# Transposed instead of multiplied squares, another order of projections, and another issuer of pages in a hybrid decoder step

## The diff under test

In the delta rule the transposes of four squares (E2, E4, the far factor NN and N2) are made by TensorE transposes of the square that was copied out, instead of by second products; a copy by ScalarE or VectorE then stands between the transpose and the product that reads it, and some copies move from VectorE to ScalarE. The projections come in the order K, K, Q, Q, V, V, and the first six K pages are issued while V is projected. All V pages are issued by SyncE, between the K pages, in the order in which TensorE frees their slots. The core of the diff:

```diff
...
-        R_PE = [0.5, 1, 2, 2.5, 3, 4, 5, 5.5, 6, 7, 8, 8.5, 9, 10, 11, 12, 13]
-        R_DVE = [1, 3, 4, 4.5, 5, 5.5, 6, 7, 8, 9, 9.5, 10, 11, 12, 13]
-        R_ACT = [1, 2, 4, 5, 5.5, 5.8, 6, 7, 9, 10, 11]
+        R_PE = [0.5, 1, 2, 2.5, 3, 4, 5, 5.2, 5.5, 5.8, 6, 6.5, 6.8, 7, 8, 8.5, 9, 9.5, 9.8, 10, 10.5, 10.8, 11, 12, 13]
+        R_DVE = [1, 3, 4, 4.5, 5, 5.5, 6, 7, 8, 9, 9.8, 10, 11, 12, 13]
+        R_ACT = [1, 2, 4, 5.2, 5.5, 6, 6.5, 7, 9, 9.5, 10.5, 11]
...
-                   for w, groups in ((w_kv, 4), (b_w_q[0], 2)) for n in range(groups) for h in range(2)]
+                   for w, groups in ((w_kv, (0, 1)), (b_w_q[0], (0, 1)), (w_kv, (2, 3))) for n in groups for h in range(2)]
...
-                if n % 2 and 3 <= n < 11:
+                if n in (3, 5):
                     out_kv((n - 3) // 2)
...
-            sp.wait_ge(kv_mm, 30)
...
+            sp.wait_ge(b_masks, 3)
...
@@ -650,17 +650,31 @@
                          2 * (n - KRING) + 2)
             def v_page(s, j):
-                page(cache_v, Vr[:, j], ld_vp[j], slice(NPG * s + j, NPG * s + j + 1))
-
-            sp.wait_ge(b_masks, 3)
-            k_pages(0, NPG)
+                page(cache_v, Vr[:, j], ld_vp[j], slice(NPG * s + j, NPG * s + j + 1), d_pv if s else None,
+                     (NPG + 1) * (s - 1) + j + 1)
+
+            def pages_of(s):
+                g = NPG * s + KRING
+                for k0, k1, v0 in ((g, g + 4, 0), (g + 4, g + 6, 4)):
+                    k_pages(k0, min(k1, NPG * NS))
+                    for j in range(v0, v0 + 4):
+                        v_page(s, j)
+                k_pages(g + 6, min(g + 8, NPG * NS))
+
+            k_pages(0, KRING)
+            out_kv(2)
+            out_kv(3)
+            sp.wait_ge(kv_mm, 30)
+            k_pages(KRING, NPG)
             for j in range(NPG):
                 v_page(0, j)
-            k_pages(NPG, NPG * (NS - 1) + 4)
+            k_pages(NPG, NPG + KRING)
+            for s in range(1, NS - 1):
+                pages_of(s)
             w_outB = b_w_out[0].rearrange("(k p) n -> p k n", p=P)
             sp.wait_ge(psc, 4 * (H - 2) + 4)
             sp.dma_start(woutB.raw[0], w_outB[:, :, 0:P]).then_inc(ld_wo[0], 16)
-            k_pages(NPG * (NS - 1) + 4, NPG * NS)
+            pages_of(NS - 1)
             sp.wait_ge(psc, 4 * H + 4)
...
                             last = tr(bk(0, u), sl(EE, u))
                     elif r == 5:
                         for u in range(4):
-                            mm(bk(0, u), sl(ET, u), sl(EE, u))
+                            last = mm(bk(0, u), sl(ET, u), sl(EE, u))
+                    elif r == 6:
+                        dve(4.5)
                         for u in range(4):
-                            last = mm(bk(3, u), sl(EE, u), sl(ET, u))
-                    elif r == 6:
+                            last = tr(bk(1, u), sl(AM_, u))
+                        last.then_inc(gpe[g], 1)
+                        dve(5)
                         for u in range(4):
-                            mm(bk(0, u), sl(E2, u), sl(PT, u))
+                            last = tr(bk(3, u), sl(E2, u))
+                        last.then_inc(gpe[g], 1)
                         for u in range(4):
-                            mm(bk(3, u), sl(E2T, u), sl(E2, u))
-                        pe.wait_ge(gdv[g], len(R_DVE) * c + upto(R_DVE, 5.5))
+                            last = mm(bk(0, u), sl(E2, u), sl(PT, u))
+                        last.then_inc(gpe[g], 1)
+                        dve(5.5)
+                        act(5.5)
                         for u in range(4):
-                            last = mm(bk(2, u), sl(E2, u), sl(E2T, u))
+                            last = mm(bk(2, u), sl(E2T, u), sl(E2, u))
                     elif r == 7:
+                        act(6)
                         for u in range(4):
-                            mm(bk(0, u), sl(E4, u), sl(PT, u))
-                        pe.wait_ge(gac[g], len(R_ACT) * c + upto(R_ACT, 6))
+                            last = tr(bk(3, u), sl(E4, u))
+                        last.then_inc(gpe[g], 1)
+                        dve(6)
+                        for u in range(4):
+                            last = mm(bk(0, u), sl(E4, u), sl(PT, u))
+                        last.then_inc(gpe[g], 1)
+                        if c and not sample:
+                            for u in range(4):
+                                mm(bk(2, u), sl(KHT, u), S[:, 4 * g + u, :])
+                        act(6.5)
                         for u in range(4):
                             last = mm(bk(1, u), sl(E4T, u), sl(E4, u))
+                        last.then_inc(gpe[g], 1)
...
+                                last.then_inc(s_dec, 1)
                         elif c:
                             for u in range(4):
-                                mm(bk(2, u), sl(KHT, u), S[:, 4 * g + u, :])
-                            for u in range(4):
-                                last = mm(bk(3, u), raw(0, u), S[:, 4 * g + u, :])
+                                mm(bk(3, u), raw(0, u), S[:, 4 * g + u, :])
+                        return
                     elif r == 8:
                         for u in range(4):
                             last = mm(bk(0, u), sl(E8, u), sl(PT, u))
                     elif r == 9:
-                        for u in range(4):
-                            mm(bk(1, u), sl(PT, u), sl(RR, u))
                         for u in range(4):
                             last = mm(bk(2, u), sl(RR, u), sl(PT, u))
                         last.then_inc(gpe[g], 1)
@@ -1052,18 +1075,28 @@
...
                     elif r == 10:
+                        dve(9)
                         for u in range(4):
-                            mm(bk(3, u), sl(NTT, u), sl(Z1, u))
+                            last = tr(bk(1, u), sl(NTT, u))
+                        last.then_inc(gpe[g], 1)
+                        act(9)
                         for u in range(4):
-                            mm(bk(0, u), sl(NTT, u), sl(NN, u))
+                            last = mm(bk(3, u), sl(NTT, u), sl(Z1, u))
+                        last.then_inc(gpe[g], 1)
+                        act(9.5)
                         for u in range(4):
-                            last = mm(bk(1, u), sl(NN, u), sl(NTT, u))
+                            last = mm(bk(0, u), sl(NN, u), sl(NTT, u))
                     elif r == 11:
+                        dve(10)
                         for u in range(4):
-                            mm(bk(0, u), sl(N2, u), sl(N2T, u))
-                        pe.wait_ge(gdv[g], len(R_DVE) * c + upto(R_DVE, 10))
+                            last = tr(bk(1, u), sl(N2T, u))
+                        last.then_inc(gpe[g], 1)
                         for u in range(4):
                             last = mm(bk(2, u), sl(N2T, u), sl(Z2, u))
+                        last.then_inc(gpe[g], 1)
+                        act(10.5)
+                        for u in range(4):
+                            last = mm(bk(0, u), sl(N2, u), sl(N2T, u))
...
-                        if n in (0, 1, 4) and h and t > 1:
-                            kv_turn(5 * (n if n < 2 else n - 2) + t - 2)
-                        if n == 5 and h and t:
-                            kv_turn(14 + t)
-                        if n in (1, 2, 5) and h == 0 and t < 2:
-                            kv_turn({1: 3, 2: 8, 5: 13}[n] + t)
+                        if n < 4 and h and t > 1:
+                            kv_turn(5 * n + t - 2)
+                        if 0 < n < 5 and h == 0 and t < 2:
+                            kv_turn(5 * n - 2 + t)
...
-            kv_turn(19)
-
             pe.wait_ge(kt_ev, 20)
-            pe.wait_ge(v_done, 10)
+            pe.wait_ge(v_done, 9)
...
+                if first:
+                    pe.wait_ge(v_done, 10)
...
@@ -1638,10 +1664,9 @@
                         link(tt(G[:, ZZ, :], G[:, ZZ, :], G[:, VS, :], ALU.add))
                     elif r == 9:
                         dve.wait_ge(gpe[g], len(R_PE) * c + upto(R_PE, 8.5))
-                        link(copy(G[:, NN, :], b[1]))
                         copy(G[:, NTT, :], b[2]).then_inc(gdv[g], 1)
                         return
-                    dve.wait_ge(gpe[g], len(R_PE) * c + upto(R_PE, r))
+                    dve.wait_ge(gpe[g], len(R_PE) * c + upto(R_PE, {6: 5.8, 7: 6.8, 10: 9.8, 11: 10.8}.get(r, r)))
                     if r == 1:
                         ins = tt(G4(KH), u4(b[2]), bc(rk, P), ALU.mult)
                     elif r == 4:
@@ -1653,11 +1678,12 @@
                         dve.wait_ge(gdv[g], len(R_DVE) * c + upto(R_DVE, 4 if r == 6 else r - 1))
                         ins = tt(G[:, PT, :], b[0], G[:, PT, :], ALU.add)
                     elif r == 10:
-                        copy(G[:, N2T, :], b[1]).then_inc(gdv[g], 1)
                         act(9)
```

(143 more changed lines are left out.)

## The computation

```python
def step(S, inp):                                # gated delta rule, one chunk
    qi, ki, vi, gi, bi = inp
    decay = exp(where(tril, gi[..., :, None] - gi[..., None, :], -inf))
    kb = ki * bi[..., None]
    lmat = where(strict, einsum('bhid,bhjd->bhij', kb, ki) * decay, 0.0)
    rhs = concatenate([vi * bi[..., None], kb * exp(gi)[..., None]], axis=-1)
    sol = triangular_solve(lmat + eye, rhs, lower=True, unit_diagonal=True)
    ...
# shared keys and values, then differential attention
k = rope(kv[..., :B_QD]); v = kv[..., B_QD:]     # kv = rmsnorm(h) @ w_kv
q = rope(h @ w_q)
past_k, past_v = cache_k[page_table], cache_v[page_table]   # 8 pages of 128 a sample
p = softmax(where(k_pos <= q_pos, q @ k.T * scale, -inf))   # two maps a head
o = (p[0] - lam * p[1]) @ v
```

## The kernel as it stood

| what | before |
|---|---|
| median of three runs | 1896.97 us |
| profiled execution, its time and span | 1896.34 us, 1894.3 us |
| TensorE busy | 1825.1 us (96%) |
| VectorE, ScalarE, GpSimd busy | 997.7, 636.4, 819.0 us |
| mean granted TensorE clock | 0.991 |
| four V pages issued by ScalarE, one time | 3.50 us |

### One profiled run, no edit

The page is one execution under the profiler, slowest core; times in us unless marked ns, Lnnn a source line. Parts: engine busy times, 40 slices in busy tenths (PEclk is TensorE's granted clock), DMA queues, the critical chain, the costliest instruction groups (busy, mean ns, idle before and its releaser), DMA issues.

```text
span 1894.3 us, 36208 instructions
## 1 busy us (share of the span) xinstructions
PE 1825.1 (96%) x14073; PEld 1686.5 (89%) x14073; DVE 997.7 (53%) x1661; ACT 636.4 (34%) x1115; POOL 819.0 (43%) x708
## 2 busy tenths in 40 slices
PE   7999999999999999999999998999989999999998
PEld 6899999999979999999997885665669999999997
DVE  5899456665555514523566345666553551552452
ACT  4433333444334322212232323444433331221221
POOL 5455534334455535545670000000048563654556
PEclk9999999999999999999999998999999999999999
DMA  5222210003463222323122325878734323222311
GB/s 147 68 77 79 78 31 23 1 1 82 128 191 96 78 86 81 89 78 89 58 82 102 128 69 195 306 298 312 263 112 123 101 78 89 78 89 67 98 58 54
DMA packets 244832, 201.84 MB, mean 107 GB/s; under 512 B 7573, under 2 KB 217751, under 8 KB 244481
## 3 DMA queue, kind: packets, MB, share of 16 engines
q1 hardware_dynamic: 235556, 170.48, 29.7%
q10 hardware_dynamic: 9164, 29.80, 4.2%
HBM read 187.72 MB, written 12.53 MB: 106 GB/s over the span
## 4 chain that ended last, share of the span: by engine, by line
PE 82%; DVE 7%; ACT 3%; ACTq 2%; issue 2%; POOL 1%; DMA 0%; DVEq 0%; SPq 0%; POOLq 0%
PE PS L691 77%; PE PS L694 5%; DVE f L1408 2%; DVE f L1480 2%; ACT f L2021 1%; ACTq L2402 1%; ACTq L2400 1%; DVE f L1405 1%; ACT f L2018 1%; DVE r L1426 1%; POOL r L2505 1%; DVE r L1744 0%; ACT r L2021 0%; DVE f L1626 0%; ACT r L2323 0%
## 5 line engine op out<-in xcount | busy, mean ns | idle before, releaser
L691 PE MATMUL PS<-r,r 128*128 128x288 f32 (+2 forms) x9120 | 1306.2, 304 | 13.1 <-DVE r L1426 4.0
L691 PEld LDWEIGHTS PS<-r,r 128*128 128x128 f32 x9120 | 1255.2, 189 | 47.5 <-issue 5.7
L1408 DVE TENSOR_TENSOR f<-PS,f 128x512 f32<-128x512 f32 (+9 forms) x433 | 208.1, 508 | 459.8 <-PE PS L691 446.2
L2640 POOL TENSOR_TENSOR r<-f,r 128x1024 fp32r<-128x1024 f32 x128 | 313.2, 2450 | 298.0 <-ACT r L2021 297.5
L2021 ACT ACTIVATE r<-f 128x1024 fp32r<-128x1024 f32 (+3 forms) x251 | 236.3, 953 | 440.1 <-PE PS L691 347.8
L691 PE MATMUL PS<-f,f 128*32 128x256 f32 (+13 forms) x2252 | 213.7, 359 | 4.1 <-POOL f L2495 1.6
L2021 ACT ACTIVATE f<-PS 128x512 f32<-128x512 f32 (+7 forms) x231 | 123.8, 552 | 259.8 <-PE PS L694 136.9
L2018 ACT ACTIVATE f<-f 128x64 f32 (+7 forms) x212 | 99.8, 490 | 317.3 <-DVE f L1790 179.5
L694 PE MATMUL PS<-f,f 128*128 128x128 f32 (+7 forms) x1189 | 166.9, 282 | 37.5 <-ACT f L2021 14.9
L2495 POOL TENSOR_TENSOR f<-f 128x1 f32<-128x1 f32 (+4 forms) x133 | 97.3, 731 | 244.6 <-PE PS L691 183.1
L2495 POOL TENSOR_TENSOR f<-f,f 128x512 f32<-128x512 f32 (+1 forms) x147 | 131.3, 916 | 150.7 <-ACT f L2021 71.6
(11 more groups left out here) (78 smaller groups left out, 754.7 us busy)
## 6 DMA issues: line engine op xcount, KB each, us to landing
f<-in_f_w_up SPq DMA_DIRECT2D x88, 512.0 KB, 3.9
f<-in_cache_k SPq DMA_DIRECT2D x64, 512.0 KB, 6.2
f<-in_cache_v ACTq DMA_DIRECT2D x56, 512.0 KB, 6.6
f<-in_a_w_in SPq DMA_DIRECT2D x32, 512.0 KB, 4.2
f<-in_f_w_down SPq DMA_DIRECT2D x32, 512.0 KB, 3.6
f<-in_a_w_out SPq DMA_DIRECT2D x16, 512.0 KB, 4.8
f<-in_w_kv SPq DMA_DIRECT2D x8, 1024.0 KB, 5.2
out<-f SPq DMA_DIRECT2D x13, 512.0 KB, 5.1
```

Source lines behind the costliest of these rows:

```text
L691: return nc.tensor.matmul(out, lhsT, rhs, start=start, stop=stop)
L1408: return V.tensor_tensor(out, a, b, op)
L2640: G_.tensor_tensor(upW.lo2[n], upW.raw2[n], upW.hi_f[n], ALU.subtract).then_inc(w_lo, 1)
```

## Timing with the edit

Run time went down by 1.4%.

The changed kernel takes 1871.11 us (median of four runs, 1869.27 to 1873.09) beside 1896.57 us of the kernel before on the same chip: ratio 0.9858, 95% interval 0.9845 to 0.9871. The profiled execution took 1873.09 us, with a span of 1871.0 us, 23.3 us shorter than the span before.

A forecast was written before the change was run, and what follows sets the result against it. TensorE was taken to bound the kernel in all three places changed. Gains of 11 us (delta rule), 8 us (after the projections) and 13 us (pairs) sum to 32 us, giving 1865 us, between 1850 and 1882.

The forecast's parts named there:

- Delta rule: 11 us forecast: Delta rule: 144 two-record products become transposes, each 119 ns less, 17 us at most; 11 us taken after waits for copies.
- copies too slow for their cover of four products: Delta rule rounds: each turned square waits for a ScalarE copy, with four products, 0.9 us, to hide it.
- more load on VectorE: Delta rule, rounds 3 to 6: these lean harder on VectorE; no separate size given.
- Projections and handover: 8 us forecast: After the projections: pages loaded during V projection and Q turned before it return most of 8.3 idle us, 8 us.
- Pairs: 13 us forecast: Seven later head pairs: SyncE's issuing removes TensorE's 14.7 us wait for ScalarE copies queued behind V page issuing, 13 us.
- The way to a slower kernel: Seven pairs: K pages wait behind V pages lacking free slots, costing 62 us, 13 us not won; 1940 us, chance 0.04.

## Looking back

### Why the prediction was right, and which terms were mis-sized

The prediction of 1865 us, with a range of 1850 to 1882, held the measured 1871.11 us, and the direction was right. Main cause of the 25.5 us: TensorE, which bounds the kernel, lost work in the delta rule and waits after the projections and in the pairs of heads. In the profiled executions its busy time fell by 15.7 us (1825.1 to 1809.4 us) of the 23.3 us by which the span fell. Put back alone, each part costs: products instead of transposes 15.7 us (1886.5 us), V pages issued by ScalarE 9.9 us (1881.57 us), first pages issued after the projections with the stores behind them 7.4 us (1877.92 us). These add up to 33 us, more than the gain; each is uncertain by 4 to 7 us, and the change also brought costs. By stages of the trace it is 9.9 us in the delta rule, 9.0 between the last projection product and the second pair (the handover) and 8.3 in the later pairs, less 4.0 us in the projections: 23.2 us against 32 forecast.

**Delta rule: 11 us forecast, 9.9 us in the trace, in part by luck.** The forecast said that 144 products of two matmul records become single records, 17 us at most, and that waits for copies give some back. In the three full chunks (all but the first) 96 of these are worth 11.4 us at the forecast's 119 ns, and the chunks became 4.2 us shorter (151.8 to 147.6 us). Of the missing 7.2 us, 3.9 us is idle time of TensorE (6.4 us, where the kernel before has 2.5), and 3.3 us is busy time that did not fall (149.3 to 141.2 us). The forecast looked for the loss in copies too slow for their cover of four products; most of the idle time came from ScalarE's other work. TensorE's wait of 1.07 us at 330.7 us ends with a copy that stood behind a sum of squares, a table load of 1.28 us and an Ln. With that work (the norm of the delta rule's output) left out, the three chunks fell by 4.1 us, 3.2 us of it idle time; in the kernel before the same omission moved them by 0.3 us. The busy time is another matter: with products again, but the copies in their new order, TensorE is busy 2.3 us longer there than before for the same 1294 records, and why is open. The forecast's other reason, more load on VectorE, is not seen: VectorE's busy time in a chunk fell from 33.4 to 31.7 us. A row of the profile that says ScalarE is busy 24 of 50 us does not show the loss: what counts is what stands in its order just ahead of the copy. The Trainium skill, "ScalarE: Activation LUTs", "What ACT_TABLE_LOAD costs", gives about 1283 ns for the load, as the trace shows (1.28 us), and a drain of 1380 ns with it; here the Ln starts 1.29 us after the load began, so no drain followed it.

The sample pass was 4.7 us shorter, of which at most 1.9 us is the transposes' share of records. The rest was not foreseen; without it the stage would have gained about 7 us. In the kernel before, TensorE waited 2.9 us there for VectorE, which had three of its four operations on 2048 elements (the decay of the samples' state) ahead of what TensorE wanted; then the clock granted from 494 to 500 us was 0.52, nearly all of it at the lower of its two levels (1.2 GHz). In the changed kernel the four operations stand behind, the wait is 0.5 us and the mean clock of the pass 1.00 instead of 0.95. Before, these operations took 3.4 us on average and up to 3.89 us beside GpSimd's; in the changed kernel two of them took 4.48 us with GpSimd idle. Leaving out ScalarE's norm work, which took GpSimd's operations from beside them, gave the kernel before 4.4 us in this pass. That the two engines hold each other up is read from the traces; no run took GpSimd's work away or put the three operations back. The Trainium skill, "SBUF — State Buffer", "SBUF: two separate sides", says that VectorE, in an operation with two inputs in SBUF, and GpSimd, when it reads SBUF, share a port pair, which the first to start holds for its whole instruction. The trace agrees: GpSimd's operation ran from 483.93 to 486.30 us, and VectorE's, begun at 484.56, ended 2.15 us after it, about the 2.24 us that it takes alone.

**Projections and handover: 8 us forecast, 5.0 us net.** The forecast was that pages loaded while V is projected, and Q turned before that, return TensorE's idle time behind the projections. The stretch from the last projection product to the second pair gained 9.0 us, a little more than forecast. TensorE no longer waits for the first K page (2.94 us before) nor for VectorE ahead of the last transposes of Q (2.95 us). And the clock granted in this stretch is 1.00 instead of 0.85, so 181 records took 22.1 us where 189 had taken 26.1; the forecast had counted idle time alone. With the first pages issued after the projections again, and the stores behind them, it grew by 6.0 us. But the projections became 4.0 us longer, a cost the forecast left out. VectorE now copies the FFN's tails between rotations instead of in groups without rotations, and TensorE waits twice for such a copy before it may turn the next tails. TensorE's waits in that stretch of the changed kernel:

```profile
PE PS L708 <- DVE f L1434: 3.0, 2, 1.5
```

The kernel before has no such wait. The remaining 1 us is work that moved: eight transposes of Q that stood in the handover are now among the projections (TensorE is busy 170.9 us there instead of 169.9, with 791 records instead of 781, and the handover has eight records fewer).

**Pairs: 13 us forecast, 8.3 us with the last pair.** This is the term that was mis-sized most. The forecast took nearly all of TensorE's 14.7 us of waits for ScalarE as caused by the page issuing. In the six full pairs those waits fell from 12.4 to 3.8 us and the pairs by 7.0 us: what is left are twelve waits of at most 0.4 us, which come without the issuing too. TensorE's busy time rose by 0.8 us for the same 1536 records; why is open. With ScalarE issuing again the six pairs took 173.2 us, and those waits 14.2 us. So the cause was right and the size was a bound, not an estimate. The Trainium skill, "DMA: Bandwidth & Descriptors", "Issuing engines are not separate DMA queues", calls the time to initiate a DMA usually small relative to the DMA itself. The trace agrees (four pages cost ScalarE 3.50 us, 0.9 us each, and a page landed 6.6 us after its issue, by the median), but that time counted here, since copies for TensorE stood behind it.

**The way to a slower kernel, K pages held up behind V pages, did not come.** The pairs ran at 310 GB/s with a DMA share of 0.85, and no wait of TensorE for a page is left in the six full pairs. A milder form of it is real: with stores between the sixth and seventh page in SyncE's order, the kernel with late pages took 1885.36 us, and 1877.92 us with the stores behind.

### What to carry to other kernels

A float32 transpose of a square cost TensorE one record (109 ns) where the product cost two (228 ns). So a transpose in the place of a second product gains, but the count of records is an upper bound (4.2 us of 11.4 in the three chunks here), and the copy it needs must not be queued behind unrelated work: read the copying engine's timeline just ahead of the copy, not its busy share. A wait total between two engines is an upper bound on what removing one cause can win; subtract the waits of the same kind that the cause can't have made. When a reorder frees a stage's end, list what was in the old gaps (here copies of tails), because it will stand somewhere else.

### What the runs showed of the hardware

- The granted clock fell where TensorE had waited, and products behind the wait ran slower. In the handover before, TensorE was busy 1.46 of the 5 us from 1153 us; from 1156.5 to 1166.5 us the clock was 0.50, the lower of its two levels (1.2 GHz), and it was back at 1.00 (2.4 GHz) from 1167 us. The mean was 0.85 over that handover, 0.81 from 1145 to 1184 us with late pages and stores between them, and 1.00 when the pages were early. A removed wait gave back more than its own length: of the handover's 9.0 us, 3.9 us is less busy time, about 0.9 us of it for the eight records that moved away.
- VectorE's product of two 128x2048 operands in SBUF took 2.24 us with GpSimd idle (two in 4.48 us) and up to 3.89 us while GpSimd worked; GpSimd's 128x384 operation took 0.83 us alone and 2.88 us in that company.
- A float32 product of 128x128 tiles is two matmul records on TensorE and a transpose one: with 144 of them products again, its busy time in the delta rule rose from 264.9 to 280.6 us, 109 ns for each.
